# Decay of a chunked state-space scan: the column term as a per-head bias of the exp, with the logarithm of dt folded in

**Profiler page.** One profiled execution on the slowest core, in us unless ns is written; L12 is line 12 of the kernel. 1 busy time (PEld: TensorE's weight loads), 2 busy tenths in 40 slices (PEclk: granted clock), 3 DMA queues, 4 the chain that ended last, 5 costly groups with the idle time before them and its releaser, 6 DMA issues.

```text
span 3233.0 us, 59098 instructions; the slowest of 8 cores (3202.8 to 3233.0 us)
## 1 busy us (share of the span) xinstructions
PE 2856.2 (88%) x17558; PEld 1443.3 (45%) x17558; DVE 1759.0 (54%) x3936; ACT 1443.3 (45%) x3462; POOL 1337.8 (41%) x1877
## 2 busy tenths in 40 slices
PE   3765799999999999999999999999999999978963
PEld 2343345554455445544455445544554445534431
DVE  4556357742875377644874386536774386425321
ACT  2443336542664346542664266533654265424321
POOL 1045530755056512664065513662165505652320
PEclk9966799999999999999999999999999999988976
DMA  9977566985533544334533553344433543356567
GB/s 184 218 155 211 171 206 174 222 212 192 183 133 123 192 153 152 129 132 177 178 123 121 206 163 131 125 163 166 168 124 121 194 143 128 102 208 229 186 214 259
DMA packets 89350, 547.36 MB, mean 169 GB/s; under 512 B 10992, under 2 KB 11248, under 8 KB 35392
## 3 DMA queue, kind: packets, MB, share of 16 engines
q1 hardware_dynamic: 81952, 492.66, 43.9%
q0 software_dynamic: 7088, 50.92, 10.1%
HBM read 514.42 MB, written 80.57 MB: 184 GB/s over the span
## 4 chain that ended last, share of the span: by engine, by line
PE 66%; DMA 12%; DVE 8%; issue 7%; ACT 3%; POOL 2%; SPq 0%; DVEq 0%; ACTq 0%; POOLq 0%
PE psf L404 43%; PE psf L551 13%; DMA s_wsl<-wb_gat 2%; PE psf L604 1%; PE psf L600 1%; PE psf L601 1%; DMA yp<-s_xb 1%; ACT s_junk L679 1%; PE psf L498 1%; DMA s_wsl<-w_z 1%; DMA s_wsl<-w_xbc 1%; POOL s_xg L1403 1%; PE psf L440 1%; DMA wb_xbc<-s_wsl 1%; DMA s_wsl<-w_ada 1%
## 5 line engine op out<-in xcount | busy, mean ns | idle before, releaser
L404 PE MATMUL psf<-s_uT,s_wsl 128*128 128x512 bf16 (+1 forms) x4032 | 825.9, 363 | 89.3 <-DMA s_wsl<-wb_gat 33.0
L404 PEld LDWEIGHTS psf<-s_uT,s_wsl 128*128 128x128 bf16 x4032 | 366.5, 100 | 530.3 <-issue 136.3
L551 PE MATMUL psf<-s_wsl,s_HD 128*128 128x512 bf16 (+1 forms) x2112 | 495.5, 380 | 13.1 <-DMA s_wsl<-wb_dn 11.5
L404 PE MATMUL psf<-s_VT,s_wsl 128*128 128x512 bf16 (+1 forms) x2304 | 485.9, 356 | 13.2 <-DMA s_wsl<-wb_up 8.8
L1403 POOL TENSOR_TENSOR s_xg<-s_xs_all,s_wts 128x256 bf16<-128x256 bf16 (+1 forms) x264 | 176.3, 668 | 652.7 <-DVE s_wts L1177 652.3
L1422 POOL TENSOR_TENSOR s_zs_all<-s_ybf,s_zs_all 128x256 bf16<-128x256 bf16 (+1 forms) x264 | 185.8, 704 | 481.7 <-DVE s_ybf L1209 479.9
L1190 DVE TENSOR_TENSOR s_Mg<-s_E,psf 128x512 bf16<-128x512 f32 (+1 forms) x264 | 176.7, 669 | 266.0 <-ACT s_E L889 265.0
L889 ACT ACTIVATE s_E<-psf 128x512 f32<-128x512 f32 (+1 forms) x264 | 154.5, 585 | 351.5 <-PE psf L604 351.4
L757 ACT ACTIVATE s_HD<-psf,s_colp 128x512 f32<-128x512 f32 (+1 forms) x288 | 207.5, 734 | 217.6 <-PE psf L404 192.8
L551 PEld LDWEIGHTS psf<-s_wsl,s_HD 128*128 128x128 bf16 (+1 forms) x2112 | 200.2, 98 | 216.8 <-issue 18.6
L404 PEld LDWEIGHTS psf<-s_VT,s_wsl 128*128 128x128 bf16 x2304 | 201.6, 98 | 206.7 <-issue 13.6
(11 more groups left out here) (164 smaller groups left out, 4535.0 us busy)
## 6 DMA issues: line engine op xcount, KB each, us to landing
s_wsl<-wb_xbc SPq DMA_DIRECT2D x64, 1024.0 KB, 5.9
s_wsl<-wb_up SPq DMA_DIRECT2D x64, 1024.0 KB, 5.5
s_wsl<-wb_dn SPq DMA_DIRECT2D x64, 1024.0 KB, 5.0
s_wsl<-wb_so SPq DMA_DIRECT2D x36, 1024.0 KB, 7.9
s_xb<-xp SPq DMA_DIRECT2D x64, 512.0 KB, 4.5
s_wsl<-wb_z SPq DMA_DIRECT2D x32, 1024.0 KB, 6.1
s_wsl<-wb_gat SPq DMA_DIRECT2D x32, 1024.0 KB, 6.6
x_scr<-s_xb SPq DMA_DIRECT2D x32, 512.0 KB, 7.6
```

The source lines that it names most:

```text
L404: inst = e.matmul(out, lhsT=l, rhs=r, start=(i == 0), stop=(i == n - 1))
L551: inst = e.matmul(bank[j][0:nt, 0:512], lhsT=HD_[:, fc, o:o + nt], rhs=state["W"][:, kk, :], start=(fc == 0), stop=(fc == 31))
```

**Timings so far.**

| what | value |
|---|---|
| time, median of 3 (lowest, highest) | 3240.53 us (3231.71, 3655.31) |
| profiled execution | 3234.08 us, span 3233.0 us |
| TensorE matmul busy | 2856.2 us (88%) |
| VectorE, ScalarE, GpSimd busy | 1759.0 us (54%), 1443.3 us (45%), 1337.8 us (41%) |
| chain that ended last, by engine | PE 66%, DMA 12%, DVE 8%, issue 7%, ACT 3%, POOL 2% |
| exp of the decay, 128x512, line 889 | x264, 154.5 us busy, 585 ns each |
| eviction of 128x512 with a bias per partition, line 757 | x288, 207.5 us busy, 734 ns each |
| inputs times a factor per head, 128x256, line 1403 (one of three factors) | x264, 176.3 us busy, 668 ns each |

**Reference program.**

```python
def ssd_chunked(x, dt, a, bm, cm, h0):
    ...
    xr = (x.astype(f32) * dt[..., None]).reshape(b, nc, cl, G, J, P)
    a_cs = jnp.cumsum((dt * a).reshape(b, nc, cl, G, J), axis=2)
    ...
    seg = a_cs[:, :, :, None] - a_cs[:, :, None, :]
    decay = jnp.exp(jnp.where(causal, seg, -jnp.inf))
    cb = jnp.einsum('bclgn,bcsgn->bclsg', cr, br)
    y_diag = jnp.einsum('bclsg,bclsgj,bcsgjp->bclgjp', cb, decay, xr)
    decay_to_end = jnp.exp(a_cs[:, :, -1:] - a_cs)
    states = jnp.einsum('bclgn,bclgj,bclgjp->bcgjpn', br, decay_to_end, xr)
    chunk_decay = jnp.exp(a_cs[:, :, -1])
    ...
```

**Modification.** The column term of the exponent, until now a matmul of the transposed running sums with a matrix of minus ones, goes. In its place the exp takes a bias per partition and head: minus the running sum plus the logarithm of dt. One exp of 512 columns becomes four of 128. Since dt is then in the product, `outputs` reads the inputs themselves, and GpSimd makes two scaled copies of them instead of three. The setup gains a maximum with 1e-37 and an addition on VectorE, and a logarithm and a negated copy on ScalarE, each of 128x128 elements. Some waits on the third copy become waits on the second, and `negsel` goes.

```diff
@@ -186,7 +185,7 @@
     hbf = sb([128, DI], BF16, "hbf")
     Er = ring(2, [128, 512], F32, "E")
     Mr = ring(2, [128, 4, 128], BF16, "Mg")
-    xgr = ring(3, [128, 3, 256], BF16, "xg")
+    xgr = ring(3, [128, 2, 256], BF16, "xg")
     t256 = sb([128, 256], F32, "t256")
     ybfr = ring(2, [128, 256], BF16, "ybf")
     Pt = sb([96, 512], BF16, "Pt")
...
@@ -598,8 +597,6 @@
                 pe.wait_ge(S["Pt"], at("Pt", T))
                 bv = b[0:nt, 0:512].rearrange("p (h l) -> p h l", l=128)[:, :, 0:nt]
                 e.matmul(bv, lhsT=ident_b[0:nt, 0:nt], rhs=maskneg[0:nt, 0:nt].unsqueeze(1).broadcast_to([nt, 4, nt]), start=True, stop=False)
-                e.matmul(bv, lhsT=Pt[:, j * 128:j * 128 + nt], rhs=negsel[:, g * 4:(g + 1) * 4].unsqueeze(2).broadcast_to([96, 4, nt]),
-                         start=False, stop=False)
                 for hh in range(4):
                     inst = e.matmul(b[0:nt, hh * 128:hh * 128 + nt], lhsT=possel[:, g * 4 + hh:g * 4 + hh + 1].broadcast_to([96, nt]),
                                     rhs=Pt[:, j * 128:j * 128 + nt], start=False, stop=(hh == 3))
...
@@ -609,12 +606,12 @@
                 j, g = t1.items[k]
                 nt, o = t1.subs[j], t1.offs[j]
                 Mg, xg = Mr[k % 2], xgr[k % 3]
-                pe.wait_ge(S["xg"], at("xg", T, k, 2))
+                pe.wait_ge(S["xg"], at("xg", T, k, 1))
                 pe.wait_ge(S["Mg"], at("Mg", T, k))
                 b = bank_at(6, ("y", T, k), ("ybf", T, k))
                 e.matmul(b[0:nt, 0:256], lhsT=ident_b[0:nt, 0:nt], rhs=xg[0:nt, 1, :], start=True, stop=False)
                 for hh in range(4):
-                    e.matmul(b[0:nt, hh * 64:(hh + 1) * 64], lhsT=Mg[0:nt, hh, 0:nt], rhs=xg[0:nt, 2, hh * 64:(hh + 1) * 64],
+                    e.matmul(b[0:nt, hh * 64:(hh + 1) * 64], lhsT=Mg[0:nt, hh, 0:nt], rhs=xs_all[0:nt, j, g * 256 + hh * 64:g * 256 + (hh + 1) * 64],
                              start=False, stop=(hh == 3))
                 kind, value = h_in(t1, j, g)
                 pe.wait_ge(S[kind], value)
...
@@ -850,10 +847,13 @@
                 act.wait_ge(S["wts"], at("wts", T - 1))
             v = lambda a: a.rearrange("p (j h) -> p j h", h=32)
             b = bank[4]
+            act.wait_ge(S["dtf"], at("dtf", T))
+            e.activation(out=dtx[0:nt, 0:nj, :], in_=dtx[0:nt, 0:nj, :], func=AF.Ln).then_inc(S["dtg"], mark("dtg", T))
             e.activation(out=dtend[0:nt, 0:nj, :], in_=v(b[0:nt, 0:w]), func=AF.Copy).then_inc(S["acs"], mark("acs", T))
             e.activation(out=eacs[0:nt, 0:nj, :], in_=v(b[0:nt, 0:w]), func=AF.Exp).then_inc(S["eacs"], mark("eacs", T))
+            act.wait_ge(S["csT"], at("csT", T))
+            e.activation(out=da[0:nt, 0:nj, 1, :], in_=v(b[0:nt, 0:w]), func=AF.Copy, scale=-1.0).then_inc(S["nacs"], mark("nacs", T))
             e.activation(out=cdB[:, 0:nj, :], in_=v(b[:, 128:128 + w]), func=AF.Exp).then_inc(S["cdB"], mark("cdB", T))
-            act.wait_ge(S["csT"], at("csT", T))
             if T:
                 act.wait_ge(S["seg"], at("seg", T - 1, tiles[T - 1].lk))
             pt = lambda a: a.rearrange("p (j l) -> p j l", l=128)[:, 0:nj, 0:nt]
...
@@ -884,9 +884,13 @@
                     act.wait_ge(S["seg"], at("seg", T, i))
                     act.wait_ge(S["Mg"], at("Mg", T, i - 2) if i >= 2 else at("wts", T) * 0)
                     act.wait_ge(S["Pt"], at("Pt", T))
-                    sv = bank[5][0:n_, :].rearrange("p (h l) -> p h l", l=128)[:, :, 0:n_]
-                    ev = Er[i % 2][0:n_, :].rearrange("p (h l) -> p h l", l=128)[:, :, 0:n_]
-                    e.activation(out=ev, in_=sv, func=AF.Exp).then_inc(S["E"], mark("E", T, i))
+                    ji, gi = t1.items[i]
+                    if i == 0:
+                        act.wait_ge(S["ebias"], at("ebias", T))
+                    for hh in range(4):
+                        inst = e.activation(out=Er[i % 2][0:n_, hh * 128:hh * 128 + n_], in_=bank[5][0:n_, hh * 128:hh * 128 + n_],
+                                            func=AF.Exp, bias=da[0:n_, ji, 1, gi * 4 + hh:gi * 4 + hh + 1])
+                    inst.then_inc(S["E"], mark("E", T, i))
                 if i <= K:
                     for j, half in halves_at(t1, i):
                         yg_evict(t1, j, half)
...
@@ -1111,7 +1115,7 @@
                             norm2_evict(t, j)
             nt, nj = t1.subs[0], len(t1.subs)
             dve.wait_ge(S["dtm"], at("dtm", T))
-            dve.wait_ge(S["dtL"], had("dtL", T - 1))
+            dve.wait_ge(S["ebias"], had("ebias", T - 1))
             e.tensor_tensor(out=dtx[0:nt, 0:nj, :], in0=bank[bk("dtm", T)][0:nt, 0:nj * 32].rearrange("p (j h) -> p j h", h=32),
                             in1=rhead[0:nt, 0:32].unsqueeze(1).broadcast_to([nt, nj, 32]), op=ALU.add).then_inc(S["dtx"], mark("dtx", T))
...
@@ -1149,17 +1153,25 @@
             dve.wait_ge(S["dtL"], at("dtL", T))
             if T:
                 dve.wait_ge(S["csT"], at("csT", T - 1))
-                dve.wait_ge(S["xg"], at("xg", T - 1, tiles[T - 1].lk, 2))
+                dve.wait_ge(S["xg"], at("xg", T - 1, tiles[T - 1].lk, 1))
+            if T:
+                dve.wait_ge(S["E"], at("E", T - 1, tiles[T - 1].lk))
             dve.wait_ge(S["di"], at("di", "arow"))
             for q in range(3):
                 inst = e.tensor_tensor(out=da[0:nt, 0:nj, q, :], in0=dtb[0:nt, 0:nj, :], in1=arow[0:nt, :].unsqueeze(1).broadcast_to([nt, nj, 32]),
                                        op=ALU.mult)
             inst.then_inc(S["da"], mark("da", T))
+            e.tensor_scalar(out=dtx[0:nt, 0:nj, :], in0=dtb[0:nt, 0:nj, :], scalar1=1.0e-37, scalar2=None, op0=ALU.max).then_inc(
+                S["dtf"], mark("dtf", T))
             for u in pre[:2]:
                 unit(t, u)
             dve.wait_ge(S["cdB"], at("cdB", T))
             e.tensor_tensor(out=dtend[0:nt, 0:nj, :], in0=bank[4][0:nt, 128:128 + nj * 32].rearrange("p (j h) -> p j h", h=32),
                             in1=dtend[0:nt, 0:nj, :], op=ALU.subtract).then_inc(S["dif"], mark("dif", T))
+            dve.wait_ge(S["nacs"], at("nacs", T))
+            dve.wait_ge(S["dtg"], at("dtg", T))
+            e.tensor_tensor(out=da[0:nt, 0:nj, 1, :], in0=dtx[0:nt, 0:nj, :], in1=da[0:nt, 0:nj, 1, :], op=ALU.add).then_inc(
+                S["ebias"], mark("ebias", T))
             pt = lambda a: a.rearrange("p (j l) -> p j l", l=128)[:, 0:nj, 0:nt]
             R, Q = Er[0][0:96, :], Mr[0][0:96, :, :].rearrange("p a b -> p (a b)")
             dve.wait_ge(S["P0"], at("P0", T))
...
@@ -1269,9 +1281,7 @@
         e.tensor_scalar(out=maskneg[:], in0=U_f[:], scalar1=1.0, scalar2=1.0e30, op0=ALU.subtract, op1=ALU.mult)
         e.tensor_tensor(out=selt, in0=ident_b[0:96, 0:32], in1=ident_b[0:96, 32:64], op=ALU.add).then_inc(S["di"], mark("di", "sel", 0))
         dve.wait_ge(S["di"], at("di", "sel", 0))
-        e.tensor_tensor(out=possel[:], in0=selt, in1=ident_b[0:96, 64:96], op=ALU.add).then_inc(S["di"], mark("di", "sel", 1))
-        dve.wait_ge(S["di"], at("di", "sel", 1))
-        e.tensor_scalar(out=negsel[:], in0=possel[:], scalar1=-1.0, scalar2=None, op0=ALU.mult).then_inc(S["di"], mark("di", "selok"))
+        e.tensor_tensor(out=possel[:], in0=selt, in1=ident_b[0:96, 64:96], op=ALU.add).then_inc(S["di"], mark("di", "selok"))
         dve.wait_ge(S["pi"], at("pi", "iota"))
         for gi, w in enumerate(POOL_W):
             inst = e.tensor_scalar(out=cmin[:, gi, :], in0=iot, scalar1=float(w), scalar2=None, op0=ALU.min)
...
@@ -1399,7 +1409,7 @@
                 pool.wait_ge(S["tte"], at("tte", T, 3, t1.lj // 2))
                 pool.wait_ge(S["st"], at("st", T, k - 3) if k >= 3 else had("st", T - 1, tiles[T - 1].lk))
                 pool.wait_ge(S["wts"], at("wts", T))
-                for qi, src in enumerate((wts[0:nt, j, g * 4:(g + 1) * 4], rhead[0:nt, 64 + g * 4:64 + (g + 1) * 4], dtb[0:nt, j, g * 4:(g + 1) * 4])):
+                for qi, src in enumerate((wts[0:nt, j, g * 4:(g + 1) * 4], rhead[0:nt, 64 + g * 4:64 + (g + 1) * 4])):
                     e.tensor_tensor(out=xg[0:nt, qi, :].rearrange("p (h d) -> p h d", d=HD), in0=xs_g,
                                     in1=src.unsqueeze(2).broadcast_to([nt, 4, HD]), op=ALU.mult).then_inc(S["xg"], mark("xg", T, k, qi))
                 pool.wait_ge(S["cdB"], at("cdB", T))
```

More of the change, by code:

```diff
@@ L154, in build_once @@
     possel = sb([96, 32], BF16, "possel")
-    negsel = sb([96, 32], BF16, "negsel")
     colp = sb([128, NCOL], F32, "colp")
@@ L698, in yg_evict @@
             nt = t.subs[j]
-            act.wait_ge(S["xg"], at("xg", t.ti, j * NG + half * 4 + 3, 2))
+            act.wait_ge(S["xg"], at("xg", t.ti, j * NG + half * 4 + 3, 1))
             act.wait_ge(S["ygt"], at("ygt", t.ti, j, half))
@@ L836, in scan_and_mlp @@
             if T:
-                act.wait_ge(S["xg"], at("xg", T - 1, tiles[T - 1].lk, 2))
```

(1 more changed line is left out.)

**Predicted.** The prediction took TensorE to set the pace in the scans beside the MLP, busy 39.26 of 40 us. Its terms, 49 - 15 - 5 - 2 = 27 us gained, gave 3213 us, range 3190 to 3237 us.

**Outcome.** Change in run time: -1.0%.

| | before | after |
|---|---|---|
| time, median (lowest, highest) | 3240.53 (3231.71, 3655.31) us, first three executions | 3200.78 (3195.07, 3285.68) us, five |
| the times at the usual clock | 3231.71, 3234.08, 3240.53 us | 3195.07, 3198.86, 3200.78, 3203.67 us |
| ratio after / before, 95% interval | | 0.9896 [0.9882, 0.991] |
| median span of the cores of each die, profiled execution | 3219.4, 3217.9 us | 3187.0, 3185.6 us |
| TensorE matmul busy | 2856.2 us | 2780.2 us |

The kernel is 1.0% faster, some 34 us; the mean span of the eight cores fell by 31.8 us. Some executions of either kernel ran at a lower clock on one die or both, among them three of the five before in this comparison, and the ratios leave them out.

What follows compares the result with a forecast made beforehand.

Steps and rivals of the forecast that it cites:

- empty half slots: Six places in a tile where the next scores wait for the masked product; 42 places give back 0.35 us each, 15 us.
- the cost of four biased exps: ScalarE's four exps of 128 columns with bias instead of one of 512: 0.4 us more in all per item.
- the setup: New operations ahead of the split sums, which are ready just before scores: some 0.7 us in each of eight tiles, 5 us lost.
- the first scan: The scan with no MLP, said to hang on the chain through the exp and on transfers: 2 us lost.
- the column matmul: TensorE in seven scans beside the MLP: removing it saves 0.22 us in each of 224 items, 49 us gained.
- way to a slower kernel: Four exps take 1.5 us, ScalarE falls behind, TensorE stalls 0.6 us in a third of items; near 3250 us, no separate chance.
- off the path: GpSimd's third product in the scans beside the MLP, GpSimd busy about 31 of 40 us: its removal was counted as no gain.

**Why the prediction was right in its direction and main cause, and wrong in its other terms.**

The forecast was 27 us of gain, 3213 us, within 2% of before. Measured were 1.04%, about 34 us, and a median of 3200.78 us. The main cause was named rightly: TensorE, the engine that sets the pace, has one matmul less in each item. But four other steps failed: the wait at half of the empty half slots, the cost of four biased exps, the setup, and the first scan. The sum came close partly because their errors met, which is luck.

In what follows, an item is a chunk by a group of four heads, 32 to a scan, and a step is the time from the first weight load of an item's scores to that of the next. Seven of the eight long scans have MLP products dealt out between the items, in two half slots a step, six of which stay empty in a scan; the first scan has none.

**Main cause: the column matmul, right in kind, its 49 us near the measured sum partly by chance.** It was counted as 0.22 us of TensorE in each of 224 items beside the MLP, 49 us. In the scans beside the MLP most steps became 0.19 to 0.23 us shorter. With this matmul alone put back, adding zeros, the scans became 50.3 us longer and the kernel was 0.4% slower than before the change (ratio 1.0041, interval 1.0027 to 1.0056). But only 43.6 us of them lie beside the MLP: in the steps of items 6, 11 and 18 TensorE waited for another engine, and the matmul cost 0.12 us or less. The other 6.7 us lie in the first scan, for which the prediction counted nothing of it. The Trainium skill, "TensorE: Matmul & The Clock Gate", section "Wait — 56ns, not 53.3ns?", gives 215.7 ns from one warm matmul of 512 columns to the next; the trace agrees, 0.22 us at a granted clock of 1.00, the 2.4 GHz level.

**Give-back at the empty half slots: right in place, wrong in the wait at three of six, and too small.** The prediction said that at six places in a scan, where a step has an empty half slot, the next scores wait for the masked product, and it priced the 42 places at 0.35 us, 15 us. In the third scan of the slowest core the six steps became 0.09 to 0.67 us longer, 1.98 us together, where six shorter exponents would have saved 6 x 0.22 = 1.32 us. That is 3.3 us a scan and 23 us in seven; 2.5 us of it is put down to the setup (below), which leaves 0.5 us for each place.

- The wait for the masked product is there in the steps of items 0, 16 and 27. Items 16 and 27 gave back 0.37 us each, as forecast; item 0 gave back 0.89 us, 0.35 us of it the setup's.
- In item 11's step TensorE waited for the normalized input of a later tile (1.42 us on the mean, 0.82 us before), since ScalarE's norm statistics came late behind the longer exps: 0.79 us given back. In item 22's it waited for an eviction of ScalarE right behind the exps (1.57 us, 1.03 us before): 0.57 us. In item 6's it waited for VectorE's update of the state: 0.31 us. These three make half of the 3.3 us, the first two by ScalarE's falling behind, which the prediction had only in its way to a slower kernel.
- The term that was mis-sized is the exp. Four exps of 128 columns with a bias were put at 0.4 us more than one of 512; they take 1.14 us against 0.60 us, 0.54 us more. With one exp of 512 columns and no bias the same six steps became 0.66 us shorter, with four exps and no bias 0.27 us shorter: the bias accounts for 2.25 of the 3.3 us, the split for 0.39, and the last 0.66 is the setup, item 11's step, which stayed as it was, and 0.09 us of item 6's. Over the seven scans the kernel with one unbiased exp gained 40.4 us and the one with four 39.0 us, against 25.5 us: 13.5 us for the bias operand and 1.4 us for the split. (That is less than seven times the six steps, since the step of item 18 went the other way, by 0.36 us a scan.)

An estimate from the Trainium skill, "ScalarE: Activation LUTs", section "What ACT_TABLE_LOAD costs", puts a 128-wide ACTIVATE at 186 + 0.833 x 128 = 293 ns, and each operand of one value per partition adds about 93 ns. The trace agrees within 20 ns: medians of 278 ns without the bias and 368 ns with it.

**Setup, right in kind, too dear.** Predicted were 0.7 us in each of eight tiles, 5 us (the product is 5.6 us). The logarithm and the negated copy on ScalarE delay the split sums; the addition on VectorE does not. The weight load of the exponent stands 0.43 us idle behind the first product of the scan where it stood 0.12 us. The step of item 0 in the kernel with one unbiased exp shows 0.35 us for it, 2.5 us in seven scans; no run took the setup out alone, so this share is read from the trace. The two new operations of ScalarE start 0.21 and 0.17 us ahead of the next, less than their length.

**The first scan, wrong in direction.** The prediction called GpSimd "off the path" from a window of a steady scan, where GpSimd was busy 31 of 40 us, and counted 2 us lost in the first scan. In the first scan no MLP stands between the items, and GpSimd's scaled copies were in the chain of work that ended last, with 16 us of its 167. The scan got 6.4 us shorter. With the third product put back into the changed kernel, it got 9.0 us longer again, and the kernel went from a ratio of 0.9896 to 0.995 (0.9927 to 0.9973). With the third product taken out of the kernel before and nothing else changed, the first scan got 4.6 us shorter and the seven others 4.7 us together. The column matmul, too, was worth 6.7 us in the first scan.

**The sum.** Between the kernel before and after stand two of the measured kernels, each one part further: without the third product the scans got 9.3 us shorter; with the four biased exps and the setup besides, 27.7 us longer; without the column matmul, 50.3 us shorter. That makes 31.9 us, the whole of the 31.8 us by which the mean span of the cores fell. What became slower was forecast as 15 + 5 + 2 = 22 us and is nearly 28 us; the 9.3 us on the other side was not forecast at all. Taken by scans, with 4.4 of the setup's 5 us in seven tiles, the forecast leaves 49 - 15 - 4.4 = about 30 us for the seven beside the MLP, which gained 25.5 us, and a loss of 2.6 us for the first, which gained 6.4 us: 4 us too much and 9 us too little. The way to a slower kernel, where ScalarE falls behind with the norm statistics and the evictions in a third of the items, occurred in two steps of a scan, those of items 11 and 22, at 0.79 and 0.57 us each. ScalarE was busy 32 of 40 us in the same window, and 24 of the 31 steps kept their 0.2 us.

**What to carry to other kernels.**

When work moves from a saturated engine to a slack one, the gain is the removed time in every item where the saturated engine does not wait (here all but three of 31 steps); the loss is found at the few items where nothing fills the wait for the slack engine. Count the empty slots in the schedule, and at each look for the wait that ends last: it can be for another result that stands behind the longer instruction in the slack engine's queue (here norm statistics and an eviction, 1.4 of the 3.3 us given back in a scan). Price each with the whole new chain; here the operand per partition was the dear part of it (13.5 us) and the split of the instruction the cheap one (1.4 us). Take "off the path" from every stage that runs the operation: a prologue that runs the same loop without its filler has another limit.

**What the runs showed of the hardware that was not expected.**

Four exps of 128 columns from PSUM took 0.78 us where one of 512 took 0.60 us: started back to back, they lie 0.157 us apart at the median though each is 0.278 us long, so each of the three further pieces costs 0.06 us. With an operand of one value per partition they lie 0.25 us apart and are 0.368 us long. So the operand adds 0.09 us both to the length and to the distance, and is not hidden by the overlap of neighbours, which is 0.12 us in both cases.
